# Differential attention: how the projection of a later head is dealt over the tiles of this head

## The diff under test

A head's 24 steps were dealt 5, 5, 5, 5, 4 over its tiles. They are now dealt 5, 5, 6, 4, 4, and the five of tile 1 are split: three end the part of q ahead of the product with the values, two begin the part of k behind it. VectorE's copy of k (`take(h + 2, 1)`) moves from the end of its tile 3 to behind the copy of tile 2's output, ahead of the next maximum.

```diff
+DIFF_STEPS = [0, 5, 10, 16, 20, 24]
...
 # TensorE, in a tile, behind the transposes of the probabilities
                             if h + 2 < HEADS:
 
                                 s0 = 3 * KT * (h + 2)
-                                project(s0 + 5 * tile, s0 + min(5 * tile + 5, 3 * KT))
+                                project(s0 + DIFF_STEPS[tile], s0 + (KT if tile == 1 else DIFF_STEPS[tile + 1]))
...
                             product(acc[3][:, 768:896], terms).then_inc(pv_done, 1)
+                            if h + 2 < HEADS and tile == 1:
+                                project(s0 + KT, s0 + DIFF_STEPS[2])
                             qt += 1
...
 # VectorE, in a tile
                                 copy_o(h, tile - 1)
                             elif h:
                                 copy_o(h - 1, 4)
+                            if h + 2 < HEADS and tile == 3:
+                                take(h + 2, 1)
...
-                            if h + 2 < HEADS and tile in (1, 3, 4):
+                            if h + 2 < HEADS and tile in (1, 4):
                                 take(h + 2, tile // 2)
```

## The computation

```python
q, k, v = jnp.split(h @ p['diff_w_in'][j], 3, axis=-1)
...
q, k = axial_rope(q), axial_rope(k)
k = jnp.concatenate([cache['cache_k'][:, j].astype(k.dtype), k], axis=1)
v = jnp.concatenate([cache['cache_v'][:, j].astype(v.dtype), v], axis=1)
...
p = jax.nn.softmax(jnp.einsum('bqhcd,bkhcd->bhcqk', qi, kf) * scale, axis=-1)
w = p[:, :, 0] - lam * p[:, :, 1]
return jnp.einsum('bhqk,bkhe->bqhe', w, vf)
...
o = rms_norm(o, p['diff_subln'][j]) * (1.0 - lam_init)
y = o.reshape(bsz, n, D_MODEL) @ p['diff_w_out'][j].astype(F32)
```

## Baseline

| what | us |
|---|---|
| median of three runs | 3197.68 |
| lowest and highest run | 3195.78, 3197.78 |
| the profiled execution, its own time | 3195.63 |
| its span in the trace | 3193.8 |
| TensorE matmuls busy | 2992.1 (94%) |
| VectorE busy | 2137.6 (67%) |
| ScalarE busy | 1001.9 (31%) |
| GpSimd busy | 860.4 (27%) |

### Its profile

How to read it: one execution, slowest core, us unless ns; L and a number is a source line. 1 busy time by engine, 2 the same in 40 slices (tenths; PEclk the granted TensorE clock), 3 DMA queues, 4 the chain that set the end, 5 groups by cost and what they waited for, 6 DMA issues and landing times.

```text
span 3193.8 us, 52252 instructions
## 1 busy us (share of the span) xinstructions
PE 2992.1 (94%) x22030; PEld 2877.5 (90%) x22030; DVE 2137.6 (67%) x3771; ACT 1001.9 (31%) x1538; POOL 860.4 (27%) x404
## 2 busy tenths in 40 slices
PE   5999999989999989999989888889999997999998
PEld 3799999889999989999988777779999996999997
DVE  5587377566777778657855666758837755884884
ACT  2333233223222233222332333433323333332332
POOL 0133333322222223323322111123333330333332
PEclk8999999999999999999999999989999998999999
DMA  8343433411111243333431111124333450222222
GB/s 350 137 157 121 150 120 129 143 48 60 50 52 58 78 142 118 121 135 111 158 102 61 38 37 44 53 100 155 120 123 115 139 184 14 76 73 80 93 86 80
DMA packets 99018, 336.42 MB, mean 105 GB/s; under 512 B 11616, under 2 KB 20064, under 8 KB 98016
## 3 DMA queue, kind: packets, MB, share of 16 engines
q1 hardware_dynamic: 87408, 316.07, 28.1%
q10 hardware_dynamic: 11376, 17.01, 1.5%
HBM read 325.24 MB, written 7.80 MB: 104 GB/s over the span
## 4 chain that ended last, share of the span: by engine, by line
PE 84%; DVE 11%; ACT 2%; issue 1%; DMA 1%; SPq 0%; ACTq 0%; DVEq 0%
PE acc L523 56%; PE acc L555 6%; PE acc L830 4%; PE acc L511 3%; PE acc L582 3%; PE acc L570 2%; PE acc L760 2%; PE acc L539 2%; PE acc L649 2%; DVE hgrn_qs L1623 1%; DVE ffn_sq L1400 1%; PE acc L690 1%; DVE ffn_rstd L1388 1%; DVE diff_prob L1771 1%; DVE h_lo L1424 1%
## 5 line engine op out<-in xcount | busy, mean ns | idle before, releaser
L503 POOL TENSOR_TENSOR w_lo<-w_raw,w_hi 128x1024 fp32r<-128x1024 f32 (+2 forms) x400 | 860.2, 2157 | 2303.7 <-ACT w_hi L1004 2303.3
L1871 DVE SCALAR_TENSOR_TENSOR ffn_acc_v<-acc,ffn_conv,ffn_acc_v 128x441 f32<-128x441 f32 (+3 forms) x880 | 542.9, 617 | 263.9 <-ACT ffn_acc_v L1337 263.9
L523 PE MATMUL acc<-h_hi,w_hi 128*128 128x320 f32 x2688 | 617.1, 311 | 0.0
L523 PE MATMUL acc<-h_hi,w_lo 128*128 128x320 f32 x2688 | 612.4, 309 | 0.0
L523 PE MATMUL acc<-h_lo,w_hi 128*128 128x320 f32 x2688 | 612.3, 309 | 0.0
L1871 DVE SCALAR_TENSOR_TENSOR ffn_acc_a<-acc,ffn_conv,ffn_acc_a 128x441 f32<-128x441 f32 (+3 forms) x880 | 543.3, 617 | 58.8 <-ACT ffn_acc_a L1337 50.1
L1004 ACT ACTIVATE w_hi<-w_raw 128x1024 fp32r<-128x1024 f32 (+2 forms) x400 | 371.4, 933 | 520.0 <-DMA w_raw<-in_wall 261.2
L523 PEld LDWEIGHTS acc<-h_hi,w_hi 128*128 128x128 f32 x2688 | 447.8, 188 | 5.0 <-issue 4.6
L523 PEld LDWEIGHTS acc<-h_lo,w_hi 128*128 128x128 f32 x2688 | 449.4, 188 | 0.0
L523 PEld LDWEIGHTS acc<-h_hi,w_lo 128*128 128x128 f32 x2688 | 449.4, 188 | 0.0
L1432 DVE SCALAR_TENSOR_TENSOR x<-acc,mod,x 128x512 f32<-128x512 f32 x320 | 160.7, 544 | 244.2 <-PE acc L523 217.7
(11 more groups left out here) (245 smaller groups left out, 4104.4 us busy)
## 6 DMA issues: line engine op xcount, KB each, us to landing
w_raw<-in_wall SPq DMA_DIRECT2D x552, 512.0 KB, 3.4
w_start<-in_wall SPq DMA_DIRECT2D x40, 512.0 KB, 10.5
x<-in_x SPq DMA_DIRECT2D x1, 2560.0 KB, 11.0
out_y<-pool_h SPq DMA_DIRECT2D x8, 320.0 KB, 2.3
pool_w<-in_pool_w ACTq DMA_DIRECT2D x2, 1024.0 KB, 7.1
pool_inv<-in_inv ACTq DMA_DIRECT2D x1, 1280.0 KB, 5.9
box_kept<-box ACTq DMA_DIRECT2D x1, 1088.0 KB, 14.4
box<-box_kept ACTq DMA_DIRECT2D x1, 1088.0 KB, 6.4
```

Source lines behind the costliest of these rows:

```text
L503: nc.gpsimd.tensor_tensor(w_lo[t % RAW][:, at], w_raw[t % RAW][:, at], w_hi[n % SLOTS][:, at].bitcast(F32), ALU.subtract).then_inc(lo_done, 1)
L523: mm = nc.tensor.matmul(ps[:, c0:c1], w[:, wk], h[:, c0:c1], start=(k == 0 and u == 0), stop=(k == nk - 1 and u == 2), skip_group_check=True)
L1871: ins = V.scalar_tensor_tensor(out=out, in0=src, scalar=conv[:, c10 + w:c10 + w + 1], in1=out, op0=ALU.mult, op1=ALU.add)
```

## A guess before measuring

TensorE was taken to set the pace in heads 0 to 5 of layer 2's attention. Removed waits of 5 + 6 + 5 = 16 us, less a little absorbed later, gave 3183 us, 8 in 10 between 3177 and 3193.

## Measured

Change in run time: -0.99%.

The kernel after takes 3165.55 us (median of four runs, 3163.63 to 3166.34), the kernel before 3197.73 us in the same comparison: 32.2 us less, a ratio of 0.9901 with a 95% interval of 0.9886 to 0.9916. It is faster, as forecast, but by more than twice the forecast 14.7 us, and the time lies under the range of 3177 to 3193 us.

What follows compares the result with a forecast made beforehand.

Steps and rivals of the forecast that it cites:

- the copies of q and k: Layer 2 attention, heads 0 to 5: TensorE's waits for VectorE's copies of q and k go, 5 and 6 us.
- the wait ahead of the transposition of v: Tile 3: the 11.5 us wait loses about 1 us a head, 5 us, through a sixth step in tile 2.
- the wait ahead of the rotation in tile 0 stays: Tile 0: the wait of 18.2 us has four steps ahead of it as before, and stays.
- the sum of 16 us for the stops: Heads 0 to 5: 5 us for q, 6 for k and 5 for the sixth step in tile 2.
- that the stops cost only as long as they last: TensorE, heads 0 to 5: each step priced at 0.93 us, removed stops counted at their listed waits.
- that later stages absorb a little: Behind the six heads: later stages take back a little of the 16 us, no separate size given.
- The route to slower: Heads 0 to 5: scores delayed 1.86 us, a maximum 0.82; both paid against a gain of 11, 3203 us; slower 0.03.

## Review

### Why the prediction was right in its direction and wrong in its size

The main cause of the 32.2 us: TensorE no longer stops for the copies of q and k and stops for less time ahead of the transposition of v, worth 19.9 us in heads 0 to 5; and because it stops less, it also falls less often to half its clock, worth 10.0 us there. From the first rotation of head 0 to that of head 6, these are the kernel before, the kernel after, and the kernel before and after with their long stops filled with matmuls that nobody reads (window; its length, TensorE busy and matmuls, granted clock, DMA share, GB/s):

```profile
1722.01:2020.02 298.01, 256.16 (x1660) 0.94 0.12 41
1722.88:1991.05 268.17, 243.71 (x1659) 0.98 0.14 45
1721.64:2005.14 283.50, 263.95 (x1844) 0.99 0.13 43
1719.94:1983.58 263.64, 253.53 (x1780) 0.99 0.14 46
```

The change took 29.84 us off these heads, and 19.86 us where the long stops were filled and the clock no longer fell in heads 1 to 5 of either kernel (the 0.99 comes from the start of head 0, where all four have some 3 us at 0.50). The other 9.98 us are the clock's: filling gave back 14.51 us before and 4.53 us after. In heads 1 to 4 alone, which are 21.70 us shorter, the shares are 13.25 and 8.45 us.

**Right: the copies of q and k.** The forecast said that VectorE's copy of q would run under the product and that of k under the transposes, 5 and 6 us. From 1745 us to the end of head 5, TensorE's waits for q were 5.0 us and for k 6.1 us before; none are left. The copy of q, 0.82 us, runs during the product of 1.34 us.

**Right: the wait ahead of the transposition of v.** The forecast was 5 us of 11.5, by a sixth step of 0.93 us in tile 2. It fell from 11.5 to 6.2 us, in a head from 2.33 to 1.45 us. The weighting on VectorE that ends it took 3.10 us before and 3.11 us after, so what stayed, stayed for the reason given.

**Right: the wait ahead of the rotation in tile 0 stays.** It was 18.2 us before and after.

**Right in kind, a fifth short: the sum of 16 us for the stops.** The forecast added up listed waits, and those fell by 16.4 us (5.0, 6.1 and 5.3). With the long stops filled, the change took 19.86 us off heads 0 to 5. A stop costs more than its listed wait: in the filled kernels tile 1 of head 2, from the rotation of k to the transposition of v, took 10.19 us before (from 1825.74 us) and 8.94 us after (from 1817.41 us), 1.25 us less for a wait of 1.01 us. In an unbroken row a pair of the projection's matmuls starts every 0.29 us and lasts 0.46 us; most of the rest looks like this overlap, which a stop breaks.

**Wrong: that the stops cost only as long as they last.** The forecast priced every step at 0.93 us, from thirty matmuls that took 4.63 us, and counted a stop by its own length. Behind many of the stops matmuls take longer, and this is the step that failed. Two lines of the chain show six matmuls of one step in tile 3, the first of the kernel before, behind a stop of 2.33 us:

```profile
1852.11 1.61 PE acc L830 x6
```

and the second of the kernel with the split of tile 1 alone, behind a stop of 2.31 us in the same place:

```profile
1846.40 0.90 PE acc L831 x6
```

A matmul takes 0.268 us in the one and 0.150 us in the other; the granted clock there was at 0.50 and at 1.00. The forecast's own price had some of this in it: the clock was at 0.58 from 1823.25 to 1823.70 us, where the 4.63 us begin. In the kernel after the same thirty matmuls take 4.39 us at clock 1.00, 0.146 us each.

Heads 1 to 4 had 30.8 us at 0.50 before and 9.9 us after, and TensorE was busy for 28.5 and 9.7 us of that. At 0.268 against 0.146 us a busy microsecond at half rate loses 1 - 0.146 / 0.268 = 0.455 us, so an estimate is 13.0 us before and 4.4 us after. Filling the stops measured 13.05 and 4.60 us. This term, 10 us in heads 0 to 5, was missing from the sum. It could have been read ahead: the chain of the kernel before that gave the 4.63 us has such lines of 1.61 us too, and its heads 1 to 4 have mean clocks of 0.90 to 0.94.

The Trainium skill, "TensorE: Matmul & The Clock Gate", section "Terms", puts the penalty of such time at about the time below full clock times (1 - K/N), half of it at half clock. An estimate by this section of the Trainium skill is 15.4 us for the four heads before; the run measured 13.05 us, and the measurement decides: TensorE stood idle for some 2 us of that time, and a matmul of 320 columns takes 0.146 us at the full clock, more than half of its 0.268 us.

**Wrong: that later stages absorb a little.** Head 6 begins 28.97 us earlier (1991.05 instead of 2020.02 us), and the whole span is 29.9 us shorter, so nothing was taken back behind the six heads.

**The route to slower did not open.** It had the two steps behind the product delay the next scores, and the early copy of k delay a maximum. VectorE did wait 1.63 us for the scores behind the two steps, where it had waited 1.24 us for the same scores before, and the maximum behind the copy of k started at 1841.11 us, as soon as that copy was done. But no wait of TensorE grew: the two that are left are 18.2 us, as before, and 6.2 instead of 11.5 us.

What stays open: two of the places where the clock no longer falls, the rotations of heads 2 and 5, still have their stop of 3.3 us. Why it fell there before and not after is not shown, so for some 3 us of the clock's 10 the cause is open. The whole time fell by 32.2 us, the traced span by 29.9 us; the interval of the ratio, 27 to 36 us, holds both.

### What to carry to other kernels

Where TensorE stands still again and again for a microsecond or three, read the granted clock of the work behind each stop, and not only the stop: here a stretch at half clock added about 1.5 us behind a stop of 2 to 3 us. Price a stop that a change takes away with the slow work behind it, and test the clock's share by filling the stop with matmuls that nobody reads. A copy that must come between two parts of a projection was free here when other TensorE work at least as long stood between the parts: a copy of 0.82 us under a product of 1.34 us.

### What the runs showed of the hardware

The length of a stop did not decide by itself whether the clock fell. In tile 3 of heads 1 to 4 a stop of 2.3 us was followed by the lower clock in the kernel before, which had also stopped for 1.01 us for q in tile 1. With the split alone, without that earlier stop, the stop of 2.31 us in the same place was followed by clock 1.00. A stop of 3.3 us at the rotation was followed by the lower clock in all of heads 1 to 4 before, in three of them after, and in two of them with the six steps of tile 2 and the early copy of k alone. What decides was not tried.

VectorE's weighting is slow where GpSimd's subtraction is running as it starts. Between 1766 and 1981 us the kernel before makes 18 weightings of 128x768: the ten that start during a subtraction take 1.93 to 3.10 us, the eight others 1.02 us each. The same holds for a product of single columns, `small`, that stands ahead of each weighting. GpSimd and VectorE in head 2 of the kernel before, timelines (start us, us, instruction, idle before):

```profile
1847.20 2.34 POOL L503 TENSOR_TENSOR w_lo<-w_raw,w_hi 128x1024 fp32r<-128x1024 f32 x1 [17.96 <-ACT w_hi L1004]
...
1854.68 0.16 DVE L1769 TENSOR_TENSOR small<-small 128x1 f32<-128x1 f32 x1
...
1866.33 2.34 POOL L503 TENSOR_TENSOR w_lo<-w_raw,w_hi 128x1024 fp32r<-128x1024 f32 x1 [16.79 <-ACT w_hi L1004]
1866.60 2.09 DVE L1769 TENSOR_TENSOR small<-small 128x1 f32<-128x1 f32 x1
```

The weighting of 3.10 us began 0.06 us behind the first of these subtractions. In the kernel after, the subtraction starts at 1837.09 us for 2.35 us and the weighting 0.05 us behind it, for 3.11 us. So most of the 1.45 us that TensorE still waits in tile 3 looks like this overlap, and so do some 1.9 us of the 3.3 us stop at each rotation of heads 2 to 5, since the slow `small` stands on the chain that ends it (2.10 us from 1815.97 us, ahead of the rotation at 1820.03 us). No run moved the subtraction, so that is read from the traces and not shown. The Trainium skill, "GPSIMD Engine Reference", section "Specifications", says that GpSimd's ports to SBUF are shared with VectorE, with contention for instructions with two SBUF inputs; the weighting has two. The trace agrees: `small` has two inputs and took 2.09 us, and a reciprocal with one input, started at 1866.41 us during the same subtraction, took 0.15 us.
